# Cached keys gathered four to a partition and turned by VectorE's block transposes

**Profile.** How to read it: one execution, slowest core, us unless ns; L and a number is a source line. 1 busy time by engine, 2 the same in 40 slices (tenths; PEclk the granted TensorE clock), 3 DMA queues, 4 the chain that set the end, 5 groups by cost and what they waited for, 6 DMA issues and landing times. The chain is left out here.

```text
span 3970.6 us, 65048 instructions
## 1 busy us (share of the span) xinstructions
PE 3517.1 (89%) x21092; PEld 2636.2 (66%) x21092; DVE 1636.8 (41%) x3074; ACT 1347.9 (34%) x2380; POOL 446.6 (11%) x683
## 2 busy tenths in 40 slices
PE   6999699985799999989999785999978999769998
PEld 5888588863455555555555475788856767558887
DVE  3222311323344444444454265433335676643333
ACT  3111211102233333333333243333335666632322
POOL 0000000101022222222222244000000000000000
PEclk9999899977799999999999887999989999879999
DMA  5323522445577777767776587333334343142221
GB/s 153 110 107 129 176 102 101 136 94 162 163 227 232 224 235 217 243 210 237 236 226 202 161 283 248 122 127 126 111 128 173 122 123 127 57 168 90 90 90 54
DMA packets 381103, 627.47 MB, mean 158 GB/s; under 512 B 124121, under 2 KB 182402, under 8 KB 380803
## 3 DMA queue, kind: packets, MB, share of 16 engines
q1 hardware_dynamic: 339026, 487.55, 38.2%
q0 software_dynamic: 41792, 136.48, 10.9%
HBM read 488.67 MB, written 135.22 MB: 157 GB/s over the span
## 5 line engine op out<-in xcount | busy, mean ns | idle before, releaser
L1654 PEld LDWEIGHTS att_samp_ps_t<-att_tables_ident,att_samp_k_ring 128*128 128x128 f32 x2048 | 237.7, 146 | 278.1 <-issue 227.7
L123 PE MATMUL in_ps_z<-in_w_hi,in_u_hi 128*128 128x512 f32 x952 | 374.6, 393 | 42.5 <-DVE in_w_lo L157 42.5
L1654 PE MATMUL att_samp_ps_t<-att_tables_ident,att_samp_k_ring 128*128 128x128 f32 x2048 | 338.3, 290 | 80.5 <-DVE att_samp_kt L1458 45.2
L1250 POOL DMA_DIRECT2D att_samp_v_ring<-cache_v x512 | 274.9, 537 | 976.5 <-issue 973.2
L125 PE MATMUL in_ps_z<-in_w_hi,in_u_lo 128*128 128x512 f32 x952 | 373.1, 392 | 0.0
L124 PE MATMUL in_ps_z<-in_w_lo,in_u_hi 128*128 128x512 f32 x952 | 373.0, 392 | 0.0
L1342 ACT COPY att_samp_kt<-att_samp_ps_t 128x512 f32<-128x512 f32 x256 | 149.8, 585 | 497.7 <-PE att_samp_ps_t L1654 497.0
L1458 DVE COPY att_samp_kt<-att_samp_ps_t 128x512 f32<-128x512 f32 x256 | 176.3, 688 | 291.4 <-PE att_samp_ps_t L1654 286.5
L1608 PE MATMUL att_fox_ps_o<-att_fox_prob,att_fox_v_one 128*65 128x512 f32 (+3 forms) x640 | 287.7, 533 | 3.8 <-ACT att_fox_prob L1311 3.8
L1407 DVE TENSOR_REDUCE att_fox_part_max<-att_fox_ps_n 128x1 f32<-128x512 f32 (+2 forms) x320 | 195.1, 610 | 125.6 <-PE att_fox_ps_n L1575 116.4
L123 PEld LDWEIGHTS in_ps_z<-in_w_hi,in_u_hi 128*128 128x128 f32 x952 | 180.6, 190 | 81.3 <-issue 29.0
(11 more groups left out here) (376 smaller groups left out, 7020.5 us busy)
## 6 DMA issues: line engine op xcount, KB each, us to landing
att_samp_v_ring<-cache_v POOLq DMA_DIRECT2D x512, 256.0 KB, 3.8
att_samp_k_ring<-cache_k SPq DMA_DIRECT2D x512, 256.0 KB, 3.5
tail_a_hi<-a_hi SPq DMA_DIRECT2D x34, 512.0 KB, 5.8
tail_a_lo<-a_lo SPq DMA_DIRECT2D x34, 512.0 KB, 6.1
in_w_stage<-w_in_even SPq DMA_DIRECT2D x64, 256.0 KB, 6.6
lru_u_hi<-u_hi SPq DMA_DIRECT2D x8, 2048.0 KB, 7.9
lru_u_lo<-u_lo SPq DMA_DIRECT2D x8, 2048.0 KB, 13.2
in_x<-x SPq DMA_DIRECT2D x17, 512.0 KB, 3.8
```

Of the source, the lines that this page charges most:

```text
L123: pe.matmul(out, act_hi, w_hi, start=start, stop=False)
L1250: pool.dma_start(v_ring[:, p, g, :], row(io["cache_v"], page)).then_inc(vp_in[y], 16)
L1654: last = pe.transpose(ps_t[:, a * PAGE:(a + 1) * PAGE], k_ring[:, n % 2, p, a * P:(a + 1) * P], ident[:, :])
```

**Old kernel.**

| what | value |
| --- | --- |
| time, median of 3 runs | 3967.52 us (3961.97 to 3968.7) |
| span of the profiled execution | 3970.6 us |
| TensorE (PE) busy | 3517.1 us, 89% |
| weight loads (PEld) busy | 2636.2 us, 66% |
| VectorE (DVE) busy | 1636.8 us, 41% |
| ScalarE (ACT) busy | 1347.9 us, 34% |
| GpSimd (POOL) busy | 446.6 us, 11% |
| DMA | 627.47 MB, mean 158 GB/s |

**Computes.**

```python
def fox_sample(q, k, v, logf, k_past, v_past, logf_past):
    scale = D ** -0.5
    rel = lax.cumsum(lp, axis=1, reverse=True) - lp
    cn = jnp.cumsum(logf, axis=1).transpose(0, 2, 1)
    s_past = jnp.einsum('bqhd,bkhd->bhqk', q, k_past.astype(q.dtype)).astype(F32) * scale
    s_past = s_past + cn[..., None] + rel.transpose(0, 2, 1)[:, :, None, :]
    s_new = jnp.einsum('bqhd,bkhd->bhqk', q, k).astype(F32) * scale
    s_new = s_new + cn[..., None] - cn[:, :, None, :]
    s_new = jnp.where(causal[None, None], s_new, NEG_INF)
    p = jax.nn.softmax(jnp.concatenate([s_past, s_new], axis=-1), axis=-1)
    o = jnp.einsum('bhqk,bkhd->bqhd', p[..., :P].astype(v.dtype), v_past.astype(v.dtype))
    return o + jnp.einsum('bhqk,bkhd->bqhd', p[..., P:].astype(v.dtype), v)
```

**Modification.** Keys are gathered by an indirect DMA of GpSimd, four neighbouring cached rows (8 KB) to a partition, so that one gather of 1 MB brings four pages, 32 partitions to a page; the ring holds two such gathers. VectorE turns them with four block transposes of 128x512 a step, 32x32 block by block, straight to `kt`; TensorE's page transposes and the copies out of their bank are gone. What a block transpose leaves on the partitions is 32 of a head's 64 values for four pages, so each step's scores are 16 products with 128 moving columns (8 heads, two halves) instead of four with 512. The values are loaded by the SyncE queue, with the same pages in another order of slots. The turned probabilities have a PSUM bank to themselves, which VectorE empties as before, now with a reordering copy. The softmax's maximum is made common to all partitions of a query row by two small transposes at the end of an entry, in place of a product with a swap matrix and a rescaling; ScalarE's exponentials are cut in two halves of 256. The indices of the gathers are made in the phase ahead of attention, the sample group's retention. The diff, cut to its core:

```diff
+SLOTS = 4
+QUAD = P // SLOTS
...
+    def make_index(self, dve):
+
+        dve.wait_ge(self.index_in, 16 * (SLOTS + 1))
+        dve.tensor_scalar(self.rows[:, :], self.quads[:, :], QUAD, None, ALU.mult).then_inc(self.rows_scaled, 1)
...
-        KG = G // PAGE
+        KG = SLOTS
...
+        HB = W // QUAD
+        KR = 2
...
                 if k:
-                    out += [(0.45, "s_turn", n, 0), (0.45, "s_turn", n, 1)]
+                    out += [(0.25, "s_turn", n, 0), (0.25, "s_turn", n, 1)]
...
-        k_ring = ph.sb("samp_k_ring", [P, 2, KG, W])
-        v_ring = ph.sb("samp_v_ring", [P, KG, 2, W])
+        k_ring = ph.sb("samp_k_ring", [P, KR, SLOTS * W])
+        v_ring = ph.sb("samp_v_ring", [P, 2, KG, W])
...
         @block.sync
...
-            def load_page(b, j, p):
-                page = sp.value_load(pages[0:1, bass.ds(b * NP + j * KG + p, 1)], min_val=0, max_val=io["n_pool"] - 1)
-                sp.dma_start(k_ring[:, j % 2, p, :], row(io["cache_k"], page)).then_inc(kp_in[j % 2][p], 16)
+            def load_pages(b, c, y):
+                for p in range(KG):
+                    page = sp.value_load(pages[0:1, bass.ds(b * NP + (2 * c + y) * KG + p, 1)], min_val=0, max_val=io["n_pool"] - 1)
+                    sp.dma_start(v_ring[:, y, p, :], row(io["cache_v"], page)).then_inc(vp_in[y], 16)
...
         @block.gpsimd
...
+            def gather(b, par, n):
+
+                pool.indirect_dma_start(k_ring[:, n % KR, :], None, io["cache_k"],
+                                        bass.IndirectOffsetOnAxis(ap=rows_now[:, par, n:n + 1], axis=0)).then_inc(kp_in[n % KR], 16)
...
+            def s_turn(t, i, par, n, p):
+                b, bpar = t + 1, 1 - par
+                if p < SLOTS - 1 or (static(b, NB - 2) and n + KR >= NKG):
+                    return
+                pool.wait_ge(*k_turned.at(b, n))
...
+                if n + KR < NKG:
+                    gather(b, bpar, n + KR)
+                else:
+                    gather(b + 1, par, n + KR - NKG)
...
         @block.scalar
...
-                act.copy(kt[:, n % 2, :, p * PAGE:(p + 1) * PAGE], ps_t[:, :].rearrange("p (a k) -> p a k", a=PAIRS)).then_inc(k_even.sem, 1)
...
-                act.activation(prob_s[:, c % 2, :], sc[:, c * G:(c + 1) * G], ACT.Exp,
-                               bias=stats[:, par, 0:1], accum_out=sums[:, c:c + 1]).then_inc(s_exped.sem, 1)
+                for g in range(2):
+                    half = slice(g * G // 2, (g + 1) * G // 2)
+                    last = act.activation(prob_s[:, c % 2, half].rearrange("p (y i s) -> p y s i", y=2, s=SLOTS),
+                                          sc[:, c * G:(c + 1) * G][:, half].rearrange("p (y s i) -> p y s i", y=2, s=SLOTS), ACT.Exp,
+                                          bias=stats[:, par, g:g + 1], accum_out=sums[:, g, c:c + 1])
+                last.then_inc(s_exped.sem, 1)
...
         @block.vector
...
             def s_turn(t, i, par, n, p):
-                if p % 2 == 0:
-                    return
+
                 b = t + 1
-                dve.wait_ge(*s_turned.at(b, n * KG + p))
-                if p == 1:
+                if p == 0:
+                    dve.wait_ge(kp_in[n % KR], 16 * (b * (NKG // KR) + n // KR + 1))
                     dve.wait_ge(*s_scored.at(b, n - 2))
-                dve.tensor_copy(kt[:, n % 2, :, p * PAGE:(p + 1) * PAGE], ps_t[:, :].rearrange("p (a k) -> p a k", a=PAIRS)).then_inc(k_odd.sem, 1)
+                ins = dve.transpose(kt[:, n % 2, :, p * QUAD:(p + 1) * QUAD], k_ring[:, n % KR, p * W:(p + 1) * W])
+                if p == SLOTS - 1:
+                    ins.then_inc(k_turned.sem, 1)
...
             def s_flip(t, i, par, c):
                 dve.wait_ge(*flipped.at(t, c))
                 dve.wait_ge(*s_weighed.at(t, 2 * (c - 2) + 1))
-                dve.tensor_copy(prob_t[:, c % 2, 0:KG * P], ps_t[:, :]).then_inc(flip_kept.sem, 1)
+                dve.tensor_copy(by_quarter(prob_t[:, c % 2, :]), ps_t[:, :].rearrange("p (x n q) -> p x n q", n=SLOTS, q=NS)).then_inc(flip_kept.sem, 1)
...
         @block.tensor
...
-            def s_turn(t, i, par, n, p):
-
-                b = t + 1
-                pe.wait_ge(kp_in[n % 2][p], 16 * (b * (NKG // 2) + n // 2 + 1))
-                free = page_bank_read(t, "s_turn", (n, p))
-                if free:
-                    pe.wait_ge(*free)
-                for a in range(PAIRS):
-                    last = pe.transpose(ps_t[:, a * PAGE:(a + 1) * PAGE], k_ring[:, n % 2, p, a * P:(a + 1) * P], ident[:, :])
-                last.then_inc(s_turned.sem, 1)
...
-                for a in range(PAIRS):
-                    last = pe.matmul(ps_s[2 * R * a:2 * R * (a + 1), :], q_bd[:, bpar, y, a, :], kt[:, y, a, :],
-                                     start=False, stop=y == 1, skip_group_check=True)
+                pe.wait_ge(*k_turned.at(b, n))
+                for g in range(2):
+                    for half in range(2):
+                        for h in range(SLOTS):
+                            at, block = g * G // 2 + y * PAGE, 2 * (SLOTS * g + h) + half
+                            last = pe.matmul(ps_s[h * QUAD:(h + 1) * QUAD, at:at + PAGE], q_blk[:, bpar, block, :], kt[:, y, block, :],
+                                             start=False, stop=y == 1 and half == 1, skip_group_check=True)
                 last.then_inc(s_scored.sem, 1)
...
-                for p in range(2 * y, 2 * y + 2):
-                    for g in range(2):
-                        for a in range(PAIRS):
-                            strip, at = slice(2 * R * a, 2 * R * (a + 1)), p * P + 2 * R * a + R * g
-                            last = pe.matmul(ps_v[strip, g, :], prob_t[:, c % 2, at:at + 2 * R], v_ring[:, p, g, a * P:(a + 1) * P],
-                                             start=c == 0 and p == 0, stop=c == NVC - 1 and p == KG - 1 and g == 1, skip_group_check=True)
+                for p in range(KG):
+                    for a in range(PAIRS):
+                        at = p * P + (a // 2 * 2 + y) * QUAD + a % 2 * 2 * NS
+                        last = pe.matmul(acc[a * QUAD:a * QUAD + 2 * NS, :],
+                                         prob_t[:, c % 2, at:at + 2 * NS],
+                                         v_ring[:, y, p, a * P:(a + 1) * P], start=c == 0 and y == 0 and p == 0, stop=False, skip_group_check=True)
...
+            def s_peak_turn(t, i, par):
+                b, bpar = t + 1, 1 - par
+                pe.wait_ge(*s_topped.at(b))
+                pe.wait_ge(*flip_kept.at(t))
+                pe.sem_inc(pe_passed, 1)
+                pe.transpose(ps_t[0:2, 0:P], top_s[:, bpar, :], ident[:, :]).then_inc(peak_turned.sem, 1)
...
-    arrays["cache_k"] = inp["cache_fox_k"].reshape(n_pool, PAGE, W)
+    arrays["cache_k"] = inp["cache_fox_k"].reshape(n_pool * QUAD, SLOTS * W)
```

More of the change, by code:

```diff
@@ L203, in __init__, with by_slot @@
         self.per_store = 16 * 2 * (P // NP)
+    @staticmethod
+    def by_slot(rows):
+        return rows[:, :, :].rearrange("p h (i s) -> p h s i", s=SLOTS)
     def at(self, t):
@@ L928, in samp_events @@
                 if k:
-                    out += [(0.45, "s_turn", n, 0), (0.45, "s_turn", n, 1)]
+                    out += [(0.25, "s_turn", n, 0), (0.25, "s_turn", n, 1)]
                 if v and n == 0:
-                    out.append((0.45, "s_flip", 0))
+                    out += [(0.45, "s_flip", 0), (0.2, "s_flip_new")]
+                if k and n == 0:
+                    out.append((0.5, "s_score_new"))
                 if k:
-                    out.append((0.45, "s_turn", n, 2))
+                    out.append((0.25, "s_turn", n, 2))
                     if n:
@@ L937, in samp_events @@
                     out.append((1.0, "s_weigh", c, y))
-                if k and n == 0:
-                    out.append((0.3, "s_score_new"))
                 if k:
-                    out.append((0.45, "s_turn", n, 3))
+                    out.append((0.25, "s_turn", n, 3))
                     if n and y == 0:
@@ L975, in kinds @@
             def kinds(e):
-                return {"page" if k in ("s_turn", "s_flip") else k for k in (x[0] for x in e[1:])}
+                return {x[0] for x in e[1:]}
             def early(e):
@@ L1117, in attention @@
         s_topped = ph.count("s_topped")
+        peak_turned = ph.count("s_peak_turned")
+        most_made = ph.count("s_most_made")
+        neg_made = ph.count("s_neg_made")
+        back_turned = ph.count("s_back_turned")
         negated = ph.count("s_negated")
@@ L1128, in attention @@
         stat_moved = ph.count("s_stat_moved")
-        shared = ph.count("s_shared")
-        closing = ph.count("s_closing", 9, 18)
+        closing = ph.count("s_closing", 3, 6)
         out_kept = ph.count("s_out_kept")
@@ L1216, in s_score @@
                     load_bias(b + 1, n // 2 + 2 - NVC)
-            one, step = run({"s_turn": s_turn, "s_score": s_score})
```

(99 more changed lines are left out.)

329 lines of the change are left out of this document (161 added, 168 removed).

**Outcome.** Run time went down by 5.2%.

| kernel | median | runs | ratio to before, 95% interval |
| --- | --- | --- | --- |
| before | 3968.11 us | 3961.97 to 3969.34 (4) | |
| changed | 3753.22 us | 3750.26 to 3774.73 (4) | 0.9478 [0.9451, 0.9504] |

The change takes 5.2% off. The profiled execution has a span of 3748.6 us, 222 us less than before.

A forecast was written before the change was run, and what follows sets the result against it. The prediction took the keys' gather loop to set the pace, 125 us or so a head; eight heads saving 8 x 25 = 200 us and the opening some 15 more gave 3750 us, between 3650 and 3890.

The forecast's parts named there:

- two terms: Attention phase: the saving's two parts, eight heads at 8 x 25 = 200 us and the opening at some 15 us.
- the head that the saving was counted from: Attention phase before the change: a stretch of 150 us, about one head, with TensorE busy 139.07 us.
- the wait that was to set the new pace: Key ring: a slot frees after its fourth transpose, is wanted about one step later, with a 1 MB gather in between.
- 364 us would go if TensorE alone counted: TensorE, attention phase: 338.3 us busy and 80.5 us idle of page transposes go, less 55 us; not all expected.
- 55 us for shorter score products: TensorE scores: 4096 short products cost 202 us, like the weighing products, in place of 146.6, adding 55 us.
- 22 us more VectorE work a head: VectorE: loses 256 copies (176.3 us), gains 512 block transposes (352 us); about 22 us more a head.
- the gather's trip of 8 to 9 us: Key gathers, each step: estimated 8 to 9 us, from a half as large gather's 2.8 us issue and 6.8 us landing.
- a head at 125 us: Attention heads after the change: 16 steps paced by the keys' gathers make 125 us or so a head.
- the DMA engines' work was to allow 114 us at best: Attention heads: the same bytes keep the DMA engines busy about 114 us, bounding a head's gain at 36 us.
- Eight heads were to give 200 us: Attention heads: each of eight heads saves 25 us, 200 us in all.
- the opening was to give 15 us: Attention phase's opening: some 15 us more saved beside the eight heads.
- The strongest way to the other side: Heads: gather rounds of 10 us beside values' traffic, 160 us a head, 4050 us total; chance of slower 0.10.

**Why the prediction came out right, and what in it was wrong.**

The forecast was 3750 us and the time is 3753 us. That it came out so close is partly luck: two terms missed in opposite directions, the head that the saving was counted from was too short by 10 us, and the wait that was to set the new pace does not.

**The main cause.** Turning the cached keys on TensorE cost the phase twice, in TensorE's time and in the hand-over of a single PSUM bank, and the change ends both. With TensorE's 2048 transposes put back into the changed kernel, writing where no engine waits for them, the time went in one run from 3753 to 3860 us: 107 of the 215 us came back, 105 of them in the eight heads, which had gained 165, and none in the opening (the stretch in which the first entry's scores are made, up to the loads of the second head), which had gained 47. So TensorE's time is the larger part of what the heads gained. With all transposes kept in the old kernel and only the copies out of the bank cut to a quarter of their columns, the old kernel fell by 94 us, from 3965 to 3871 us, 30 of them in the opening. With the copies kept and three transposes of four left out, it fell by 101 us, 15.5 of them in the opening. Over the whole kernel roughly half of the gain is TensorE's time; that the other half is the hand-over is shown for the opening by these two runs and the timeline below, and is in part argued for the heads.

The timeline of the old kernel's opening shows the hand-over (start us, us, operation, idle time before and its releaser):

```profile
943.28 1.12 PE L1654 MATMUL att_samp_ps_t<-att_tables_ident,att_samp_k_ring 128*128 128x128 f32 x4
944.44 0.69 DVE L1458 COPY att_samp_kt<-att_samp_ps_t 128x512 f32<-128x512 f32 x1 [4.90 <-PE att_samp_ps_t L1654]
945.27 0.63 PE L1654 MATMUL att_samp_ps_t<-att_tables_ident,att_samp_k_ring 128*128 128x128 f32 x4 [0.45 <-DVE att_samp_kt L1458]
945.94 0.58 ACT L1342 COPY att_samp_kt<-att_samp_ps_t 128x512 f32<-128x512 f32 x1 [4.55 <-PE att_samp_ps_t L1654]
946.67 0.63 PE L1654 MATMUL att_samp_ps_t<-att_tables_ident,att_samp_k_ring 128*128 128x128 f32 x4 [0.77 <-ACT att_samp_kt L1342]
```

Four transposes, a copy, then the next four, each waiting for the other: 2.0 us from this page's transposes to the next page's, and 1.4 us to the one after it, with little to overlap. An entry has 64 pages, and TensorE was busy only 98.9 of the opening's 151.2 us; 28.0 us of its idle time were waits for these copies (18.0 for VectorE's, 10.0 for ScalarE's). The changed kernel's block transposes go from SBUF to SBUF, so that round is gone.

On this the Trainium skill, "VectorE: DVE Perf Modes", section "The three transpose paths", lists TensorE's transpose as going to PSUM and VectorE's, in blocks of 32x32, as going to SBUF. The trace agrees: the 512 copies out of PSUM (688 ns on VectorE, 585 ns on ScalarE) have no counterpart in the changed kernel.

**TensorE's saving, point by point.** The prediction said that 364 us would go if TensorE alone counted, from 338.3 us of busy time and 80.5 us of idle time less 55 us for shorter score products. This term was mis-sized. Put back, the 2048 transposes brought 107 us. Busy times of groups on TensorE overlap: four transposes last 0.6 us in the timeline of the old kernel, but the next product starts 0.35 to 0.56 us after their start. One such pair (start us, us, operation):

```profile
1504.57 0.60 PE L1654 MATMUL att_samp_ps_t<-att_tables_ident,att_samp_k_ring 128*128 128x128 f32 x4
1504.92 0.48 PE L1592 MATMUL att_fox_ps_k<-att_fox_q_a,att_fox_k_a 128*128 128x512 f32 x1
```

The transposes put back showed 283 us as a group and lengthened TensorE's busy time in the phase by 175 us (999.2 to 1174.5 us). The score products were no dearer by 55 us either: their busy time is 152.7 us, after 146.6 us. The 55 us also compared unlike things, 202 us of weight loads and the idle time before them with 146.6 us of busy products; by the first measure the short products came to 176.2 us (113.7 busy and 62.5 idle).

**VectorE.** The prediction took 688 ns for a block transpose, by the copy of the same shape; the trace has 688 ns. It counted 22 us more VectorE work a head; a middle head (the third to the sixth) shows 16.9 us more (75.8 to 92.7 us). VectorE does not pace the heads: with three block transposes of four left out, 28 us less VectorE work a head, a middle head lost 5.9 us and the kernel 36 us.

**The new bound.** The prediction said that the gather's trip of 8 to 9 us would set the step and a head at 125 us; the DMA engines' work was to allow 114 us at best. Its sum does not come out: 16 steps of 8 to 9 us are 128 to 144 us. The trip was of the predicted size, 5.4 to 9.4 us where VectorE waited for it and 7.8 us in the median, and 58 of 128 steps waited, 78.4 us in all. But it doesn't set the step: with room for a third gather in flight the waits fell to 28.3 us and the time by 27 us only. Half of the values' bytes, at a DMA share of 0.66 instead of 0.81, gave 24 us. TensorE still does most to pace the heads, busy 121.9 of 137.4 us, and its 15.6 us of idle time a head are spread over many waits, of which each of these runs relieved a part. The largest in four middle heads of the changed kernel, in the view of waits (us in total, times, longest):

```profile
PE att_fox_ps_n L1632 <- DVE att_fox_part_max L1457: 14.4, 14, 3.1
PE att_samp_ps_s L1697 <- DVE att_samp_kt L1507: 7.1, 18, 0.8
PE att_samp_ps_t L1747 <- issue: 6.0, 4, 2.1
PE att_fox_ps_o L1666 <- ACT att_fox_prob L1369: 5.6, 4, 1.4
PE att_fox_ps_x L1640 <- DVE att_fox_neg_top L1469: 5.1, 4, 2.3
```

The first and the last are the prompt's maxima, which stand in VectorE's queue behind block transposes and their waits for gathers; the keys themselves come second. With a third gather in flight the first row fell from 14.4 to 5.4 us: a late gather reaches TensorE mostly through the prompt's work behind it in VectorE's queue.

The trip was longer than an estimate from the Trainium skill: "DMA: Bandwidth & Descriptors", section "Anatomy of one DMA — SWDGE (gpsimd) path", fits one DMA of GpSimd's at about 2.0 us plus the bytes over 436 GB/s, which is an estimate of 4.4 us for 1 MB. The trace doesn't agree with it here, at 5.4 to 9.4 us beside the values' loads; with half of those loads' bytes the median in the heads fell from 8.0 to 7.0 us.

**The sum.** Eight heads were to give 200 us and gave 165; the opening was to give 15 us and gave 47. In the opening the gain is the end of the round of transpose, copy and wait, not TensorE's time by itself, since with the transposes put back where nothing waits for them it took 102.6 us, after 104.1. The 200 us came near for a wrong reason: they were 25 us a head from a head of 150 us, while a middle head of the old kernel took 160.6. A head of 125 us, the predicted pace, would have saved 35 us each from there, 285 us in all, and the total would have come out near 3670 us. About 10 us more lie behind the phase, within the scatter between executions. The strongest way to the other side, a head of 160 us paced by the gathers, did not come: a middle head takes 137 us.

**What stays open.** The shares of TensorE's time and of the hand-over don't add up as separate costs, since each fills the other's waits; the three runs put them at about half each and no closer. The run with short copies also took work off VectorE and ScalarE, so for the heads a part of its 94 us may be that. With the transposes put back the granted clock was higher too, 0.99 instead of 0.96 in the middle heads, so their price may be somewhat understated. ScalarE's lighter load in the changed kernel (58.1 to 45.1 us in a middle head) was not tried by itself; TensorE's waits that ScalarE ended, those for the bank apart, are 8.7 us in four middle heads before and 9.5 us after, so no gain is seen there. Nor were the other parts of the change, the values' new queue and the new way to the maximum; TensorE waited 8.4 us for values before and 7.3 us after. The 15.6 us that TensorE idles a head were not taken away together.

**What to carry to other kernels.**

A transpose on TensorE through one PSUM bank costs its own time and a serial round of transpose, copy and wait; look for the round first where TensorE is not full, as in an opening or an end. Here it paid to move the work to an engine with slack, though that engine's instruction is as long as the copy that it replaces and it runs 512 of them for 256 copies before: VectorE's sum, 92.7 us in a middle head, stays well under the new 137.4 us. Don't take the busy time of a group of overlapping matmuls as what the phase gets back: read the starts of the products around them.

**What the runs showed of the hardware that was not expected.**

- The granted clock of the opening fell from 0.70 to 0.55, near the lower of TensorE's two levels (1.2 GHz), when the page transposes left, with TensorE busy 66.1 of 104.1 us. In the kernel before with three transposes of four left out it was 0.53, with TensorE busy 84.9 of 135.7 us. With 256 extra transposes in the changed kernel's opening that nothing waits for, TensorE was busy 74.6 us, the clock was 0.85, and the opening took 102.6 us: more work on TensorE went with a higher clock and cost nothing there.
- GpSimd took 0.94 us (median) to issue a gather of 128 rows of 8 KB, where the gathers of 128 rows of 4 KB in an earlier phase took 2.83 us; why was not tried.
- VectorE's block transpose of 128x512 from SBUF to SBUF takes the same 688 ns as its copy of that shape out of PSUM.
